# Weight matrices of a decoder block cut in halves over the input features, with two places for them in SBUF, on one core

## The chip, the core and the metric

The kernel runs on one core of a Trainium2 chip. The metric is the time of the whole program on the device, in microseconds (us); lower is better. TensorE is called PE here, VectorE DVE, ScalarE ACT, GpSimd POOL and SyncE SP; PEld is TensorE's weight load. SP issues nearly all transfers from HBM.

## What is computed

One decoder block for 256 tokens of width 1024, all in float32. Cut to what matters here:

```python
u    = rms_norm(x, norm1_g)
proj = u @ w_in                                   # 1024 -> 4608 = 9 groups of 512 columns
y_conv = conformer_conv(proj[:, :1024], ...)      # a*sigmoid(g), 31-tap causal filter per channel,
                                                  # layer_norm, silu, @ w_conv_out
y_attn = attention(q, k, v) @ w_attn_out          # 8 heads of 64, one block of 256 keys, ALiBi
g      = sigmoid(proj[:, 2560:] + b_gates)
h      = x + (g[:, :1024] * y_conv + g[:, 1024:] * y_attn) @ w_out
u2     = rms_norm(h, norm2_g)
# top 4 of 32 experts for each token; per expert e:
hh  = u2[tok] @ w_up_gate[e] + b_up_gate[e]       # 1024 -> 2048, 8 MiB of weights
act = clamped_swiglu(hh)
out = h + gates * (act @ w_down[e] + b_down[e])   # 1024 -> 1024, 4 MiB of weights
```

The weights of 32 experts, 12 MiB each, are most of the 433 MB that a run moves.

## The kernel before

**Dense part.** The thirteen matrices of 2 MiB (`stream` at L277: nine groups of 512 columns of `w_in`, numbered 0 to 8, then 9 `w_attn_out`, 10 `w_conv_out`, 11 and 12 the two column halves of `w_out`) pass through three places in SBUF, `slots` (L91): the upper half of DOWN_ODD and the two halves of DOWN_EVEN. Matrix i uses place i % 3. These arrays, and UP_EVEN and UP_ODD, later hold expert weights; `fp32r` pieces, gates and attention tiles lie in them too, so the first experts' weights can only be loaded piece by piece, as parts of these arrays come free.

Each product is made of three matmuls (`product3`, L1117): the operands are split into a high and a low part. ACT writes the high part of a weight matrix (`weights_high`, L548, 128x2048 elements, half a matrix each time), DVE the low part by subtraction (`weights_low`, L752), PE waits for the low part (`split`, L1125). For matrices 0 to 10 the two halves are halves of the columns, for 11 and 12 of the input features; the transfer is whole in each case. Groups 2, 3 and 4 (queries, keys, values; `token_group`, L1162) go as 256-column matmuls, 96 a group; groups 5 to 8 (gates; `channel_group_bank`, L1128) as 24 matmuls to each of four channel blocks, and after each 24 of them `between(i)` (L1235), with i = 0 to 15, puts a step of attention: scores of heads 2c and 2c+1 at i = 2, 4, 6, 8; the transpose of head h's probabilities at i = h + 5; the product with the values at i = 7, 9, 11, 13. Scores c at i = 2 + 2c wait for DVE to have read the scores before (`nmx_ready`, L1199).

**Orders written out by hand.** ACT goes through a loop of its own with i = 0 to 15 (L604): at odd i the copy of a gate bank (`gate_bank`, L595, waits until PE filled it), at i = 2, 4, 6, 8 a weight half of groups 7 and 8, at i = 12 both halves of matrix 9; and at each i, in this order, exp of head i-3, scaling of head i-4, the copy of the transposed head i-5 and, at i = 7, 9, 11, 13, `ao_hi`, the copy of an attention result (L644). DVE has the 31 filter taps (`taps`, L771, four instructions to a tap of all channels) laid between its other work: low parts of groups 3 to 6, then for each head the reading of its scores (L836), a reciprocal, a few taps, weights, and at head 4, 6, 8 `attention_low` (L821), which waits for `ao_hi`. Both engines run strictly in this order.

**SP's queue.** Its order is written out too (L363 to L407). The load of matrix i waits until PE has used matrix i-3 (`used`, L332). Two pieces of experts 0 and 1 go between the matrices, the rest when the dense part ends; the last of them at L407.

**Experts.** Two sets of buffers (up and down, even and odd) alternate. For each tile of 32 tokens of an expert PE does the up product (L1428, 64 instructions), the scatter of the tile before (L1412), the gather of the next one, and the down product (L1465, 32 instructions). SP refills the first half of `up` when `up_done[0]` comes, the second half at `up_done[1]`, and `down` at `down_done`, 4 MiB each (`fetch_up` L416, `fetch_down` L432); only the third expert's up weights come in five pieces, the first two of 1 MiB (`fetch_up_sooner`, L423), the first as soon as the first expert's first row block is used. The last expert's down weights come in four pieces of 1 MiB (`fetch_last_down`, L440). After the last down product ACT and DVE form `ys` (L708, L1082) in two column halves, PE scatters them, ACT copies the sums out and the result is stored.

Of the kernel before, what the change touches and what calls it, by code (L numbers as in the profile page):

```python
# [14 lines left out]
F32 = mybir.dt.float32  # L15
# [3 lines left out]
ALU = mybir.AluOpType  # L19
# [41 lines left out]
def hybrid_block(nc, x, norm1_g, w_in, b_gates, conv_dw, conv_dw_b, conv_ln_g, conv_ln_b, w_conv_out,  # L61
# [3 lines left out]
    with ctx:  # L65
# [162 lines left out]
        def sems(names):  # L228
# [5 lines left out]
        slot_in = [sem(f"slot_in{i}") for i in range(3)]  # L234
# [3 lines left out]
        last_in = [sem(f"last_in{c}") for c in range(4)]  # L238
# [28 lines left out]
        up_done = [sem(f"up_done{c}") for c in range(UPS)]  # L267
        down_done = [sem(f"down_done{c}") for c in range(DOWNS)]
# [8 lines left out]
        stream = [(win[:, :, 512 * i:512 * i + 512], slots[i % 3].rearrange("p (k n) -> p k n", k=KD))  # L277
                  for i in range(GROUPS)]
        ATT_W, CONV_W, OUT_W = GROUPS, GROUPS + 1, GROUPS + 2
        stream.append((w_attn_out.rearrange("(k p) n -> p k n", p=P),  # L280
                       slots[ATT_W % 3].rearrange("p (k n) -> p k n", k=KC)))
        stream.append((w_conv_out.rearrange("(k p) n -> p k n", p=P),
                       slots[CONV_W % 3].rearrange("p (k n) -> p k n", k=KC)))
        wout = w_out.rearrange("(k p) n -> p k n", p=P)
        for half in range(2):
            stream.append((wout[:, :, 512 * half:512 * half + 512],
                           slots[(OUT_W + half) % 3].rearrange("p (k n) -> p k n", k=KD)))

        def w_parts(i):
            k = stream[i][1].shape[1]  # L290
            return [t[:, :].rearrange("p (k n) -> p k n", k=k) for t in (w_hi[i % 2], w_lo[i % 3])]

        def half_of(i, w, b):
            if i >= OUT_W:
                return w[:, b * KD // 2:(b + 1) * KD // 2, :]
            n = w.shape[2] // 2
            return w[:, :, b * n:(b + 1) * n]

        def arrived(eng, i):
            eng.wait_ge(slot_in[i % 3], 16 * (i // 3 + (1 if i % 3 else 0)))  # L300
# [33 lines left out]


        @block.sync
        def _(sp):
# [25 lines left out]
            for i, (src, dst) in enumerate(stream):  # L363
                if i == OUT_W + 1:
                    sp.wait_ge(cv_lo, 2)
                    load_up_rows(1, 3, 4, 1)
                if i >= 3:
                    used(sp, i - 3)
                if i == 0:
                    for c in range(4):  # L370
                        sp.dma_start(dst[:, 2 * c:2 * c + 2, :], src[:, 2 * c:2 * c + 2, :]).then_inc(g0_in[c], 16)
# [1149 lines left out]
```

## Time and profile before

| | |
|---|---|
| median of 3 runs (lowest to highest) | 1086.45 us (1086.24 to 1086.50) |
| profiled execution, its own time | 1085.77 us |
| its span, first to last instruction | 1084.0 us |
| PE busy | 896.8 us (83%), 6997 matmuls |
| DVE, ACT busy | 438.6 us (40%), 253.7 us (23%) |
| mean DMA rate over the span | 399 GB/s, 432.98 MB |
| mean granted TensorE clock | 0.92 |

Busy shares are means over a dense part of some 193 us and an expert part of some 880 us that have different limits, so they say little of either. The profile also gives each engine's busy share in 40 slices; the stretch of a slice is 27.1 us. A wait is put down to what ended it. A matmul's duration is from its issue to its modelled end; matmuls overlap, so the distance between two starts tells what one costs.

### The profile page before, as it was taken

How to read it: one execution, taken by the hardware profiler on the slowest of the kernel's cores; microseconds unless marked ns; L12 is line 12 of the kernel's file. 1: busy time of each engine (PE TensorE's matmuls, PEld its weight loads, DVE VectorE, ACT ScalarE, POOL GpSimd, SP SyncE). 2: the span in 40 equal slices, each digit the busy share in tenths (PEclk: the TensorE clock that was granted, in tenths of full speed). 3: DMA queues.
4: the chain of work that ended last, by engine and by line, in shares of the span. 5: the costliest groups of instructions: out<-in, count | busy, mean ns of one | idle time of the engine just before them, and what ended most of it. 6: DMA issues, size and time to landing. Idle time of an engine off the chain costs nothing.

```text
span 1084.0 us, 18803 instructions
## 1 busy us (share of the span) xinstructions
PE 896.8 (83%) x6997; PEld 412.4 (38%) x6998; DVE 438.6 (40%) x1106; ACT 253.7 (23%) x409; POOL 6.3 (1%) x37
## 2 busy tenths in 40 slices
PE   7999999995667669699956999977995956997666
PEld 7998997421112123133312333322331311332222
DVE  5998885432222124234422344431442312443222
ACT  4667753121111002122211122220121201212111
POOL 2000000000000000000000000000000000000000
PEclk9999999997787879899988899998998988998878
DMA  8574589999999999999999999999999999999996
GB/s 282 203 271 156 219 343 424 408 436 433 428 433 434 429 432 434 430 432 432 433 430 433 432 429 433 434 428 433 435 428 432 437 428 430 437 428 432 435 429 281
DMA packets 30647, 432.98 MB, mean 399 GB/s; under 512 B 2725, under 2 KB 3137, under 8 KB 16288
## 3 DMA queue, kind: packets, MB, share of 16 engines
q1 hardware_dynamic: 29640, 431.83, 94.2%
q10 hardware_dynamic: 984, 0.82, 0.2%
q8 instruction: 17, 0.28, 0.1%
q14 instruction: 6, 0.05, 0.0%
HBM read 431.59 MB, written 1.05 MB: 399 GB/s over the span
## 4 chain that ended last, share of the span: by engine, by line
PE 61%; DMA 30%; another core or an unknown queue 6%; DVE 1%; ACT 1%; SPq 0%; issue 0%; ACTq 0%; DVEq 0%
PE bank L1428 25%; DMA up_even<-in_w_up_gate 13%; PE bank L1122 12%; PE bank L1465 11%; DMA down_even<-in_w_down 8%; DMA up_odd<-in_w_up_gate 4%; DMA down_odd<-in_w_down 4%; PE bank L1412 3%; PE bank L1374 3%; PE bank L1346 3%; DMA down_even<-in_w_in 1%; PE bank L1442 1%; PE bank L1440 1%; DVE w_lo L755 1%
## 5 line engine op out<-in xcount | busy, mean ns | idle before, releaser
L1428 PE MATMUL bank<-up_even,reg_r 128*32 128x512 f32 x1472 | 198.3, 695 | 78.3 <-DMA up_even<-in_w_up_gate 78.3
L1428 PE MATMUL bank<-up_odd,reg_r 128*32 128x512 f32 x1408 | 182.9, 674 | 79.2 <-DMA up_odd<-in_w_up_gate 79.2
L1082 DVE SCALAR_TENSOR_TENSOR ys<-bank,gslot,ys 64x512 fp32r<-64x512 f32 x90 | 67.4, 749 | 228.7 <-ACT ys L708 227.3
L1428 PEld LDWEIGHTS bank<-up_even,reg_r 128*32 128x32 f32 x1472 | 52.1, 125 | 220.6 <-issue 134.7
L708 ACT ACTIVATE ys<-bank,gslot 64x512 fp32r<-64x512 f32 x90 | 61.4, 683 | 315.5 <-PE bank L1465 314.4
L1428 PEld LDWEIGHTS bank<-up_odd,reg_r 128*32 128x32 f32 x1408 | 48.3, 122 | 210.9 <-issue 122.6
L702 ACT ACTIVATE reg_m<-reg_m 128x256 f32<-128x256 f32 x45 | 18.8, 418 | 428.3 <-DVE reg_m L1061 428.3
L1465 PE MATMUL bank<-down_odd,reg_r 128*32 128x512 f32 x704 | 81.6, 605 | 11.3 <-DMA down_odd<-in_w_down 11.3
L1061 DVE TENSOR_SCALAR reg_m<-bank 128x256 f32<-128x256 f32 x45 | 19.1, 425 | 173.6 <-PE bank L1428 173.6
L1465 PE MATMUL bank<-down_even,reg_r 128*32 128x512 f32 x736 | 83.7, 595 | 5.8 <-DMA down_even<-in_w_down 5.8
L702 ACT ACT_TABLE_LOAD x45 | 57.7, 1283 | 3.2 <-issue 2.4
L1412 PE MATMUL bank<-ys,hotT 128*128 128x512 f32 x184 | 55.5, 422 | 0.8 <-DVE ys L1082 0.7
L1374 PE MATMUL bank<-bup,sel 128*128 128x512 f32 x92 | 51.8, 645 | 0.0
L1122 PE MATMUL bank<-u_hi,w_hi 128*128 128x256 f32 x176 | 51.1, 290 | 0.2 <-DVE w_lo L755 0.2
L1122 PE MATMUL bank<-u_lo,w_hi 128*128 128x256 f32 x176 | 49.7, 283 | 0.0
L1122 PE MATMUL bank<-u_hi,w_lo 128*128 128x256 f32 x176 | 49.7, 283 | 0.0
L1346 PE MATMUL bank<-reg_h,reg_r 128*32 128x256 f32 x736 | 49.2, 385 | 0.0
L779 DVE SCALAR_TENSOR_TENSOR up_odd<-up_odd,reg_m 128x256 f32<-128x256 f32 x120 | 48.8, 478 | 0.0
L957 DVE TENSOR_SCALAR sel<-quarter_of,pick 128x128 f32<-128x128 f32 x46 | 13.0, 283 | 86.8 <-PE bank L1428 86.8
L947 DVE TENSOR_SCALAR reg_r<-iota,pos,st 128x32 f32 (+1 forms) x92 | 23.4, 298 | 61.2 <-issue 61.1
L1412 PEld LDWEIGHTS bank<-ys,hotT 128*128 128x128 f32 x184 | 30.9, 188 | 44.9 <-issue 38.8
L1465 PEld LDWEIGHTS bank<-down_odd,reg_r 128*32 128x32 f32 x704 | 20.8, 111 | 69.0 <-issue 48.1
(257 smaller groups left out, 1045.1 us busy)
## 6 DMA issues: line engine op xcount, KB each, us to landing
up_odd<-in_w_up_gate SPq DMA_DIRECT2D x30, 4096.0 KB, 47.2
up_even<-in_w_up_gate SPq DMA_DIRECT2D x28, 4096.0 KB, 40.2
down_even<-in_w_down SPq DMA_DIRECT2D x15, 4096.0 KB, 42.0
down_odd<-in_w_down SPq DMA_DIRECT2D x14, 4096.0 KB, 46.9
down_even<-in_w_in SPq DMA_DIRECT2D x6, 2048.0 KB, 9.1
up_even<-in_w_up_gate SPq DMA_DIRECT2D x6, 2048.0 KB, 14.2
down_odd<-in_w_down SPq DMA_DIRECT2D x8, 1024.0 KB, 31.9
up_odd<-in_w_up_gate SPq DMA_DIRECT2D x3, 2048.0 KB, 9.0
```

Source lines behind the costliest of these rows:

```text
L702: nc.scalar.activation(ACT_B, ACT_A, ACT.Sigmoid, scale=ALPHA).then_inc(sigm_ready, 1)
L708: nc.scalar.activation(ys[0:64, half, :], YB[r, :], ACT.Identity, scale=gslot[r, :]).then_inc(y_high, 1)
L779: ins = nc.vector.scalar_tensor_tensor(cv[:, c, :], tap, dwT[:, c, w:w + 1], cv[:, c, :], ALU.mult, ALU.add)
L947: nc.vector.tensor_scalar(hot[:, m, :], slot, pos[:, m, e], st[:, 6 + m:7 + m], ALU.is_equal, ALU.mult).then_inc(hot_built, 1)
L1061: nc.vector.tensor_scalar(ACT_A, UP[:, 0:256], LIMIT, None, ALU.min).then_inc(clip_ready, 1)
L1082: nc.vector.scalar_tensor_tensor(ys[64:P, half, :], YB[r, :], gslot[0:64, :], ys[0:64, half, :].bitcast(F32), ALU.mult, ALU.subtract).then ...
L1122: ins = mm(o, lhs(a, k), rhs(b, k), start=(k == 0 and i == 0), stop=(k == n - 1 and i == 2))
L1346: ins = mm(o[q * SLOTS:(q + 1) * SLOTS, 0:256], hot[:, m, :], hx[:, m, 256 * q:256 * q + 256], start=(m == 0), stop=(m == MT - 1))
L1374: mm(UP[:], sel[:], bup[:], start=True, stop=False, skip_group_check=True)
L1412: ins = mm(acc[2 * m + half][:], hotT[:, m, :], ys[:, half, :], start=False, stop=False, skip_group_check=True)
L1428: ins = mm(UP[q * SLOTS:(q + 1) * SLOTS, :], XT[:, k, :], up_columns(a, k, q), start=False, stop=(k == KD - 1), skip_group_check=True)
L1465: ins = mm(YB[row:row + SLOTS, :], actT[:, r, :], down[a][:, r, half * 512:(half + 1) * 512], start=(r < 2), stop=(r >= KD - 2), skip_grou ...
```

## The change

- Places: matrix 0 stays in the upper half of DOWN_ODD; all others alternate between the two halves of DOWN_EVEN. Once matrix 0 is used, two pieces of expert weights go out at once: 2 MiB of expert 1's down weights into the place that is free now (new), and the 2 MiB of expert 0's up weights that went with group 5.
- Every matrix from 1 on comes in two halves of 1 MiB with a semaphore each (`half_in`). For `w_in` from group 2 on and `w_out` the halves are over input features, for matrices 9 and 10 over columns. Half b of matrix i is loaded when half b of matrix i-2 has been used (`half_used`; for matrices 1 and 0, when the whole has been).
- Queries, keys and values: `half_products`, 512-column matmuls, 48 a group. Gates: `channel_group`, 12 matmuls to each of four channel blocks for the first half of the features, then again for the second; `between` still after each 24. A bank of two blocks is full after 72 and 96 of the 96 matmuls, not after 48 and 96.
- ACT: gate banks at i = 2, 3, 6, 7, 10, 11; weight halves of groups 7 and 8 at i = 2, 4, 7, 9. DVE: low parts of group 3 come after the first three taps and later.
- The first experts' weights are loaded in another order at the end of the dense part, expert 0's down weights in four pieces.
- Last expert: the second half of the up weights comes in four pieces of 1 MiB, the last fourth of the down weights in two column halves; each is waited for alone. In every tile the last two row blocks of the down product are ordered by column half, and `ys` of the first half waits for its own half only (`down_left`).

```diff
+        def place(i):
+            return 1 + (i - 1) % 2 if i else 0
+        def half_used(eng, i, b):
+            if b == 1 or i < 2:
+                used(eng, i)
+            elif i < GROUPS:
+                eng.wait_ge(first_half_used, i - 1)
+            elif i < OUT_W:
+                full(eng, (U_ATT, U_CONV)[i - ATT_W] + 1)
...
+            def load_half(i, b):
                 if i >= 3:
+                    half_used(sp, i - 2, b)
+                sp.dma_start(w_half(i, b)[2], half_source(i, b)).then_inc(half_in[(i - 1) % 2][b], 16)
...
+            for i in (1, 2):
+                for b in range(2):
+                    load_half(i, b)
+            used(sp, 0)
+            load_down(1, 2, 4, 1)
+            load_up(0, 3, 0)
+            for i in range(3, CONV_W):
+                for b in range(2):
+                    load_half(i, b)
...
+            def fetch_last_up(a, e, items):
+                n = 2 * FF
+                src = w_up_gate[bass.ds(e, 1), :, :].rearrange("e (p k) n -> p (e k n)", k=KD)
+                sp.wait_ge(up_done[0], items)
+                sp.dma_start(up_part(a, 0, UPK * n), src[:, 0:UPK * n]).then_inc(up_in[a][0], 16)
+                sp.wait_ge(up_done[1], items)
+                for c in range(UPK):
+                    sp.dma_start(up_part(a, UPK + c, n), src[:, n * (UPK + c):n * (UPK + c + 1)]).then_inc(last_up[c], 16)
...
             for i in range(16):
-                if i % 2 == 1 and i < 13:
-                    gate_bank((i - 1) // 2, ACT.Identity)
+                if i % 4 >= 2 and i < 12:
+                    gate_bank(2 * (i // 4) + i % 2, ACT.Identity)
...
-                if i in (2, 4, 6, 8):
-                    b = i // 2 - 1
+                if i in (2, 4, 7, 9):
+                    b = (2, 4, 7, 9).index(i)
                     weights_high(7 + b // 2, b % 2)
...
-                act.wait_ge(down_done[DOWNS - 1], n + 1)
                 act.wait_ge(hotT_ready, n + 2)
                 act.wait_ge(scattered, n + 1)
-                for half in range(2):
+                for half, done in enumerate((down_left, down_done[DOWNS - 1])):
+                    act.wait_ge(done, n + 1)
...
                 dve.wait_ge(a_ready, b + 1)
-                taps(0, 3 if b == 0 else 1, (0, 1) if b == 0 else (2, 3))
-                weights_low(3, b)
-            taps(1, 3, (2, 3))
+                taps(0, 3, (2 * b, 2 * b + 1))
 
             early_taps = 17
-            taps(3, 7)
+            taps(3, 4)
+            weights_low(3, 0)
+            taps(4, 5)
+            weights_low(3, 1)
+            taps(5, 7)
...
+            def half_products(o, lhs, rhs, b, clear, ks=range(KD // 2)):
+                for k in ks:
+                    for i, (x, y) in enumerate(((0, 0), (0, 1), (1, 0))):
+                        ins = mm(o, lhs(x, k), rhs(y, k), start=(clear and k == 0 and i == 0),
+                                 stop=(b == 1 and k == KD // 2 - 1 and i == 2), skip_group_check=True)
+                return ins
...
-                        ins = product3(bank[u % 4][:, b * T:(b + 1) * T], lambda a, k: u_r[a][:, k, m * P:(m + 1) * P],
-                                       lambda a, k: w[a][:, k, b * T:(b + 1) * T], KD)
+                        ins = half_products(bank[u % 4][:], lambda a, k: u_r[a][:, 4 * b + k, m * P:(m + 1) * P],
+                                            lambda a, k: w[a][:, k, :], b, b == 0)
...
             for i in range(5, GROUPS):
-                for b in range(2):
-                    slot = 4 * (i - 5) + 2 * b
-                    channel_group_bank(i, b, lambda: between(slot))
-                    between(slot + 1)
+                channel_group(i, lambda n: between(4 * (i - 5) + n))
```

## Rows read from the trace of the kernel before

**Rows 1.** Windows: each engine's busy time; last PE clock, DMA share, GB/s.
```profile
0.00:140.00 140.00, 133.50 (x1068) 128.02 (x1070) 115.21 (x220) 92.08 (x192) 5.51 (x35) 1.00 0.64 231
144.00:146.00 2.00, 1.49 (x12) 1.52 (x13) 2.00 (x4) 2.00 (x2) 0.00 (x0) 1.00 0.14 29
160.00:1060.00 900.00, 729.94 (x5690) 260.99 (x5688) 296.97 (x852) 148.25 (x200) 0.77 (x2) 0.91 1.00 431
```

**Rows 2.** Timeline of SP: start us, length us, line, transfer, count.
```profile
37.37 12.06 SPq L378 DMA_DIRECT2D down_even<-in_w_in  x2
179.83 4.04 SPq L359 DMA_DIRECT2D down_odd<-in_w_down  x2
194.07 6.82 SPq L428 DMA_DIRECT2D up_even<-in_w_up_gate  x5
```

**Rows 3.** Transfers issued from 145.0, 183.5, 194.07 (two), 194.96; all: KB, us to landing.
```profile
up_odd<-in_w_up_gate SPq DMA_DIRECT2D x1, 1024.0 KB, 5.3
down_odd<-in_w_down SPq DMA_DIRECT2D x1, 1024.0 KB, 16.1
up_even<-in_w_up_gate SPq DMA_DIRECT2D x2, 1024.0 KB, 8.8
up_even<-in_w_up_gate SPq DMA_DIRECT2D x1, 1024.0 KB, 9.6
down_even<-in_w_in SPq DMA_DIRECT2D x6, 2048.0 KB, 9.1
```

**Rows 4.** PE: 24 matmuls of 256 columns (chain); two of 512, six apart (timeline).
```profile
106.45 2.87 PE bank L1122 x24
162.23 0.39 PE L1122 MATMUL bank<-w_hi,u_hi 128*128 128x512 f32 x1
163.59 0.39 PE L1122 MATMUL bank<-w_hi,u_hi 128*128 128x512 f32 x1
```

**Rows 5.** Timeline of DVE: start, length, line, tiles, count, idle before.
```profile
35.91 2.28 DVE L755 TENSOR_TENSOR w_lo<-down_odd,w_hi 128x2048 fp32r<-128x2048 f32 x1
65.82 2.29 DVE L755 TENSOR_TENSOR w_lo<-down_even,w_hi 128x2048 fp32r<-128x2048 f32 x1 [0.68 <-ACT w_hi L554]
83.21 0.28 DVE L836 CUSTOM_DVE_ANT_0 reg_r<-up_odd,bank 128x128 f32<-128x128 f32 x1
87.48 0.09 DVE L836 DVE_READ_ACCUMULATOR2_ANT nmx<- 128x1 f32 x1
104.02 0.42 DVE L823 TENSOR_TENSOR ao_lo<-bank,ao_hi 128x256 fp32r<-128x256 f32 x1 [1.39 <-ACT ao_hi L644]
```

**Rows 6.** Timeline of PE: the scores of heads 2, 4 and 6, and the last product with values.
```profile
89.01 0.49 PE L1201 MATMUL bank<-up_odd 64*128 64x128 f32 x4
96.64 0.49 PE L1201 MATMUL bank<-up_odd 64*128 64x128 f32 x4 [0.41 <-DVE nmx L836]
105.05 0.49 PE L1201 MATMUL bank<-up_odd 64*128 64x128 f32 x4
124.04 0.44 PE L1220 MATMUL bank<-up_odd 128*64 128x128 f32 x4
```

**Rows 7.** Timeline of ACT: the first attention copy, a weight half, the last transposed head.
```profile
103.61 0.38 ACT L644 ACTIVATE ao_hi<-bank 128x256 fp32r<-128x256 f32 x1
103.87 1.92 ACT L554 ACTIVATE w_hi<-down_even 128x2048 fp32r<-128x2048 f32 x1
122.40 0.51 ACT L639 ACTIVATE up_odd<-bank 128x384 f32<-128x384 f32 x1
```

**Rows 8.** The chain that ended last, two pieces after 1064 us: start, length, what.
```profile
1064.88 5.20 PE bank L1428 x32
1072.78 3.49 PE bank L1465 x31
```

**Rows 9.** Window 1072 to 1076, columns as in rows 1.
```profile
1072.00:1076.00 4.00, 4.00 (x48) 1.15 (x40) 1.73 (x5) 0.00 (x0) 0.00 (x0) 1.00 0.24 98
```

**Rows 10.** The page, section 5: ACT's instructions for `ys`, count, busy us, mean ns.
```profile
L708 ACT ACTIVATE ys<-bank,gslot 64x512 fp32r<-64x512 f32 x90 | 61.4, 683 | 315.5 <-PE bank L1465 314.4
```

More of the change, by code:

```diff
@@ L276, in hybrid_block @@
         win = w_in.rearrange("(p k) n -> p k n", k=KD)
-        stream = [(win[:, :, 512 * i:512 * i + 512], slots[i % 3].rearrange("p (k n) -> p k n", k=KD))
-                  for i in range(GROUPS)]
         ATT_W, CONV_W, OUT_W = GROUPS, GROUPS + 1, GROUPS + 2
[L280 to L283, printed above, removed]
+        watt = w_attn_out.rearrange("(k p) n -> p k n", p=P)
@@ L284, in hybrid_block @@
+        wconv = w_conv_out.rearrange("(k p) n -> p k n", p=P)
         wout = w_out.rearrange("(k p) n -> p k n", p=P)
-        for half in range(2):
[L286 to L297, printed above, removed]
@@ new lines, in w_whole, with w_half, w_split @@
+        def w_whole(i):
+            return [t.rearrange("p (k n) -> p k n", k=KD) for t in (w_hi[i % 2][:, :], w_lo[place(i)][:, :], slots[place(i)])]
+        def w_half(i, b):
+            return [t[:, 2048 * b:2048 * b + 2048].rearrange("p (k n) -> p k n", k=4)
+                    for t in (w_hi[i % 2], w_lo[place(i)], slots[place(i)])]
+        def w_split(i, b):
+            if i < 2:
+                return [t[:, :, 256 * b:256 * b + 256] for t in w_whole(i)]
+            return w_half(i, b)
@@ L551, in weights_high @@
                         act.wait_ge(g0_in[c], 16)
-                else:
-                    arrived(act, i)
-                nc.scalar.activation(half_of(i, w_parts(i)[0], b), half_of(i, stream[i][1], b), ACT.Identity).then_inc(w_hi_ready, 1)
+                elif i == 1:
+                    for part in range(2):
+                        arrived(act, i, part)
+                else:
+                    arrived(act, i, b)
+                hi, _, w = w_split(i, b)
+                nc.scalar.activation(hi, w, ACT.Identity).then_inc(w_hi_ready, 1)
             weights_high(0, 1)
@@ L564, in _ @@
                                      ACT.Identity).then_inc(bank_free[u % 4], 1)
+            for b in range(2):
                 weights_high(2, b)
@@ L571, in _ @@
                                      ACT.Sigmoid).then_inc(bank_free[u % 4], 1)
+            for b in range(2):
                 weights_high(3, b)
@@ L816, in _ @@
             taps(12, 13)
[L817 to L819 removed]
+            weights_low(6, 0)
+            taps(13, 15)
+            weights_low(6, 1)
+            taps(15, early_taps)
             def attention_low(c):
@@ L1179, in out_product @@
                     claim(u)
-                ins = product3(bank[u % 4][:], lambda a, k: u_r[a][:, k, m * P:(m + 1) * P], lambda a, k: w[a][:, k, :], KD,
-                               range(first, end), before)
+                for k in range(first - 4 * b, end - 4 * b):
+                    if before:
+                        before(4 * b + k)
+                    ins = half_products(bank[u % 4][:], lambda a, k: u_r[a][:, 4 * b + k, m * P:(m + 1) * P],
+                                        lambda a, k: w[a][:, k, :], b, b == 0, (k,))
                 if end == KD:
```

160 lines of the change are left out of this document (98 added, 62 removed).

## Prediction

> **What bounds the kernel now.** I read the windows first, then SP's queue with the landings of its transfers, then the timelines of PE, DVE and ACT around attention, and last the end of the chain. In the windows the reader is to see two kernels in one: up to 140 us DMA is busy 64% of the time and PE 133.5 of 140 us, from 160 to 1060 us DMA is busy all the time at 431 GB/s [rows 1]. The expert part is bound by transfers, so the end moves only if the stream of expert weights moves as a whole or if what follows its last byte gets shorter. Two clocks set where the stream stands. One is the backlog of experts 0 and 1: its last piece goes out at about 183.5 us, the second of the two of [rows 2], and lands 16.1 us later, at 199.6 [rows 3]. The other is PE's first tile, which releases the first row block of UP_EVEN at 194.07 [rows 2]. The two refills of 1 MiB issued at 194.07 and about 194.96 took 8.8 on average, the second 9.6, so the first took 8.0 and landed at 202.1 [rows 3]. Into an idle queue (at 145 us, DMA share 0.14 [rows 1]) 1 MiB took 5.3 [rows 3]. The refill lost 2.7 us behind the backlog: PE's dense part can now end 2.7 us later before the stream notices, and a shorter dense part is worth nothing unless the backlog ends sooner too.
>
> **The early 2 MiB.** The piece of expert 1's down weights that goes out at 25 us leaves the end of the dense part. At 431 GB/s it is 2.1 MB or 4.9 us. DMA has that time early, where its queue is idle over a third of the time. So the backlog lands near 194.7, if it isn't held up by the new releases; SP's queue before the experts has one matrix half after another in it, but each is issued before the one that PE waits for. With a release later than 194 the backlog is then gone, and the stream stands at (release + 5.3) against 202.1: its shift is D - 2.7 us, D being how much later than 194.07 the first release comes, and not under -4.9.
>
> **D, first part: matmuls.** 24 matmuls of 256 columns take 2.87 us, 0.120 each; six of 512 take 1.36 us, 0.227 each [rows 4]. Groups 2 to 4 go from 288 of the one to 144 of the other: 34.5 against 32.6 us, -1.9 us on PE. Groups 5 to 8 keep 96 matmuls of 256 each, only in another order: 0.
> By the Trainium skill (TensorE: Matmul & The Clock Gate, section Back-to-back issue gap) a stream with weight loads sustains 131 ns for 512 columns, which would make it -15.7 us instead. The row disagrees for these fp32r matmuls, and with either figure PE then waits for the same scores, as follows.
>
> **D, second part: DVE is late for attention.** The low part of group 3's first half now fills DVE's gap at 35.91 while ACT and PE finish group 1 [rows 5]. After the change that half is issued at 37.4, when group 1 is used [rows 2], in place of 25.4. The 4 MiB of expert weights queued at 25.4 take 9.8 us behind a matrix that lands at 26.5, so the queue is idle again at 36.5. I take 5.5 us for the half (5.3 for 1 MiB in long rows; a whole matrix of 2 MiB takes 9.1, the upper bound [rows 3]): it lands at 42.9, ACT's part ends at 44.8. DVE has by then done its three taps and the fourth (42.7) and waits 2.1 us. So DVE reaches the scores not at 83.21 but at 83.21 - 1.3 (its four old waits there, the last and longest of 0.68 [rows 5]) + 2.2 (the half that moved behind 38) + 2.1 = 86.2, and has read those of head 1 not at 87.5 [rows 5] but at 90.4. Scores of head 2, which wait for that, start on PE at 89.01 today [rows 6], would be due at 87.1, and come at 90.4: +1.4. Everything PE saved is lost and more. At 96.64 PE waits 0.41 for DVE today; that wait goes, for DVE's own waits for exp, which lie between, shrink as it gets later: +1.0.
>
> **Third part: ACT's place at i = 7.** The weight half of group 8 moves from i = 6 and 8 to 7 and 9. At i = 7 it stands behind a gate bank that PE fills at the end of slot 7 and before the exp, the scaling, the copy and `ao_hi`, which now comes at 103.61 [rows 7]. It adds its 1.8 us (1.92, less the overlap with the next) there: 103.6 + 1.0 + 1.8 = 106.4. Behind `ao_hi` DVE's `attention_low` waits (104.02, [rows 5], it waits for it already), behind this the reading of head 5's scores, ready some 1.0 us later, and for that PE's scores of head 6, at 105.05 now with no slack [rows 6]: 107.8, D = +2.75.
> **Fourth part: the second half of matrix 9.** It may go out only when group 7 is used whole, two slots (24 matmuls and a step of attention each, some 7.3 us together) before 124.04, so at 116.7 + 2.75 = 119.5; today it waits for group 6, some 16 us sooner. It lands at 125.0; ACT's 1.9 us and the copy of the last transposed head (0.5 [rows 7]) stand in order behind it: 127.4. PE's last product with values, at 124.04 now [rows 6], is due at 126.8: +0.55. D = +3.3. Its lower end is -1.9, if ACT and DVE have slack that I don't see; the upper, with every such half at 9.1, is worked out below.
> Later loads (matrices 10 to 12) have 3 us and more between landing and use by the same count, covered by the convolution's norm and its matmuls; their cover gone, each costs what it lands late. Splitting costs SP 13 more issues, hidden by its waits; zero. `down_left` in the other tiles lies beside a full DMA queue; zero.
> Stream: 3.3 - 2.7 = +0.6 us.
>
> **The tail.** Now the last second half of `up` lands whole, and its 32 instructions run from 1064.88 for 5.20 us [rows 8], after its first three row blocks have long been there. With four pieces only the last block is left (8 of 32, 1.3 us or, at the slow clock, 1.8): PE is 3.4 us earlier. Then the down weights bind: in the window from 1072 they move 98 GB/s over 4 us, 0.39 MB, so the last byte comes at about 1073 and its landing up to 0.8 us later [rows 9]. The down product ends at 1076.27 [rows 8]. After: landing 1073.8, then half of the last fourth (4 of 32 instructions of 3.5 us, 0.45): 1074.3, so 2.0 us sooner. `ys` of the first half is made while the second is computed: 0.7 us more, an ACT instruction of L708 (683 ns [rows 10]). I take 2.6; bounds 0 (PE at the low clock from 1065 on, as it is in part now, and late for every piece) and 2.7.
> The Trainium skill (DMA: Bandwidth & Descriptors, section Bandwidth) asks for at least 1 MiB a transfer and gives 1 MB 341 against 425 GB/s for 16 MB. By it 8.4 MB in pieces would take 4.9 us more than whole, an estimate from that page, and the tail would lose. Here the last pieces of experts 0 and 1 and the first refills, 1 MiB each, lie in the window with DMA at 431 GB/s [rows 1], so I hold it unlikely; it is a rival.
>
> **Sum.** 1085.77 (profiled; span 1084.0 and 1.8 around it) + 0.6 - 2.6 = 1083.8. The median of the runs is 0.7 over the profiled one: **1084.4 us**, -0.19%. A measurement of this kernel can tell about 0.2%, 2.2 us, from no change.
>
> **Rivals.**
> 1. *Attention keeps its time* (0.27). PE busy 133.5 of 140 us speaks for slack elsewhere; scores at 105.05 without slack speak against it. D from -1.9 to +1.5, shift -4.6 to -1.2, with the tail: 1079.2 to 1082.7; middle 1081.
> 2. *Each half lands as late as a whole matrix now, slower than before* (0.11). The place is every load that may go out only when half of the matrix two before it is used. 9.1 in place of 5.5 adds 3.6 at group 3 (and so at head 2's scores) and 3.6 at matrix 9: D = 10.5, shift +7.8, less 2.6: 1091.6. It decides from D = 7.5 on, halves of 7.6 us. For it: transfers now take 9.1 in a dense part where the queue isn't full. Against: 5.3 for the same bytes.
> 3. *The tail gives nothing* (0.08). PE is at the low clock after waits and the down product follows the pieces no closer than now: 1087.1.
> 4. *Pieces move slower than whole transfers* (0.04). A matrix of 2 MiB takes 9.1 us, 4.2 over its bytes at 431 GB/s; if a tenth of that were lost between any two of the last expert's nine pieces, +3.8 us, less 2.6: 1088.3. Against it: the window at 431 GB/s.
>
> **Chances and range.** My forecast has 0.5, its own range 1082.8 to 1086.2 (D from 1.7 to 4.3, tail 1.3 to 2.7). It lies at the edge: 0.23 of it is faster by over 0.2% (under 1084.3), 0.27 within. Rival 1 is faster. Rivals 2 and half of 4 are slower, 3 and the other half within. Faster 0.50, within 0.37, slower 0.13. The range from 1080.0 to 1088.0 leaves out the fast end of rival 1 and most of 2 and 4.
>
> **What would show it.** PE's groups 2 to 4 take 32.6 us, not 34.5. DVE waits near 43 for `w_hi`. PE waits about 3 us for `nmx` before head 2's scores and 1.8 before head 6's. The first release comes at 197 to 198; the transfer that it starts lands 5 to 6 us later, not 8. At the end PE's last up block takes under 2 us from its landing, and the store comes some 10 us after the last DMA read, not 11 to 13. Wrong if PE has no wait at those scores, if the release comes before 195, or if the last 1 MiB pieces land over 3 us apart.

## The result

The changed kernel takes 1087.6 us (median of 21 runs, 1083.85 to 1090.81); the kernel before, run beside it, 1086.03 (21 runs, 1084.89 to 1086.80). The ratio is 1.0014, 95% interval 1.0008 to 1.0020: slower by 0.14%, 1.5 us, where 1084.4, faster by 0.19%, was forecast. The profiled execution took 1087.26 us with a span of 1085.5. One execution of `between_up` below took 1405.94 us at a mean granted clock of 0.557; it stands in no ratio here.

Windows of the changed kernel, as [rows 1]: the dense part moves 222 GB/s, not 231, and the expert part is bound by transfers as it was.

```profile
0.00:140.00 140.00, 127.42 (x891) 116.84 (x893) 112.81 (x218) 90.79 (x190) 5.51 (x35) 0.99 0.62 222
160.00:1060.00 900.00, 730.30 (x5689) 266.61 (x5691) 301.22 (x855) 149.00 (x201) 0.77 (x2) 0.91 1.00 430
```

SP's timeline of the changed kernel, as [rows 2]: the last piece of experts 0 and 1, and the first release, at 198.01 where it was 194.07, so D = 3.94.

```profile
187.59 0.33 SPq L380 DMA_DIRECT2D down_odd<-in_w_down  x1
198.01 7.27 SPq L460 DMA_DIRECT2D up_even<-in_w_up_gate  x5
```

Landings of the changed kernel, as [rows 3]: the first half at 37.15, the piece from 187.59 (landed at 200.3; 199.6 before), the first refill from 198.01 (landed at 204.9; 202.1 before).

```profile
down_even<-in_w_in SPq DMA_DIRECT2D x1, 1024.0 KB, 5.1
down_odd<-in_w_down SPq DMA_DIRECT2D x1, 1024.0 KB, 12.7
up_even<-in_w_up_gate SPq DMA_DIRECT2D x1, 1024.0 KB, 6.9
```

DVE's timeline of the changed kernel, as [rows 5]: its wait for the half that comes later now (1.76), its first and second scores, and its long wait for `ao_hi`.

```profile
44.24 2.29 DVE L806 TENSOR_TENSOR w_lo<-down_even,w_hi 128x2048 fp32r<-128x2048 f32 x1 [1.76 <-ACT w_hi L603]
85.33 0.28 DVE L889 CUSTOM_DVE_ANT_0 reg_r<-up_odd,bank 128x128 f32<-128x128 f32 x1
89.60 0.08 DVE L889 DVE_READ_ACCUMULATOR2_ANT nmx<- 128x1 f32 x1
107.52 0.42 DVE L876 TENSOR_TENSOR ao_lo<-bank,ao_hi 128x256 fp32r<-128x256 f32 x1 [5.17 <-ACT ao_hi L695]
```

PE's timeline of the changed kernel, as [rows 6]: the scores of heads 2, 4 and 6 and the last product with values.

```profile
89.74 0.49 PE L1284 MATMUL bank<-up_odd 64*128 64x128 f32 x4 [2.79 <-DVE nmx L889]
98.33 0.49 PE L1284 MATMUL bank<-up_odd 64*128 64x128 f32 x4
108.54 0.49 PE L1284 MATMUL bank<-up_odd 64*128 64x128 f32 x4 [1.75 <-DVE nmx L889]
128.24 0.44 PE L1303 MATMUL bank<-up_odd 128*64 128x128 f32 x4 [0.63 <-ACT up_odd L690]
```

The same timeline behind head 2's scores: two neighbours 0.21 us apart, and two of the first that are 0.12 to 0.13 apart again. The granted clock is 0.50 in the window from 91.5 to 93.5 us, the lower of the two levels (1.2 and 2.4 GHz), and 0.83 over 90 to 100 us. Fourteen matmuls at 0.213 instead of 0.120 cost 1.3 us, beside the 2.79 us of the wait itself.

```profile
91.19 0.41 PE L1218 MATMUL bank<-u_hi,w_lo 128*128 128x256 f32 x1
91.40 0.41 PE L1218 MATMUL bank<-u_hi,w_hi 128*128 128x256 f32 x1
...
93.96 0.29 PE L1218 MATMUL bank<-u_hi,w_hi 128*128 128x256 f32 x1
94.09 0.28 PE L1218 MATMUL bank<-u_lo,w_hi 128*128 128x256 f32 x1
```

PE's timeline of the changed kernel at the end, as [rows 8]: the last block of the up product, then two pieces of the down product. From its second piece on the down product waits for DMA each time; the last landing is at 1077.6.

```profile
1067.67 1.06 PE L1512 MATMUL bank<-up_odd,reg_r 128*32 128x512 f32 x8 [0.91 <-DMA up_odd<-in_w_up_gate]
1075.13 1.06 PE L1549 MATMUL bank<-down_odd,reg_r 128*32 128x512 f32 x8 [1.43 <-DMA down_odd<-in_w_down]
1077.64 1.05 PE L1549 MATMUL bank<-down_odd,reg_r 128*32 128x512 f32 x4 [0.23 <-DMA down_odd<-in_w_down]
```

**A ledger of bytes.** Where a stream is bound by transfers its lateness can be counted: the rates of 20 us windows from 0 on, summed to 300 us. The kernel before has moved 98.6 MB by then, the changed one 97.7; 0.9 MB at 431 GB/s are 2.1 us. By 180 us it was already 0.56 MB behind, although its 2 MiB went out early: from 100 to 130 us it moved 3.5 MB where the kernel before moved 5.8. The early transfer was given back by later ones: in the kernel before matrix 10 goes out at 116.74 and matrix 11 at 130.90; in the changed one their first halves go out at 127.64 and 141.71, because with two places each waits for the product of a later matrix. Some of the rest goes where the backlog of experts 0 and 1 ends and the refills begin: in 196 to 200 us the changed kernel moves 315 and 207 GB/s, the one before 288 and 364.

```profile
196.00:198.00 2.00, 2.00 (x25) 0.85 (x26) 0.87 (x5) 0.38 (x1) 0.00 (x0) 1.00 0.79 315
198.00:200.00 2.00, 2.00 (x24) 0.71 (x20) 0.00 (x0) 0.12 (x1) 0.00 (x0) 1.00 0.68 207
```

The same two windows of the kernel before:

```profile
196.00:198.00 2.00, 2.00 (x24) 0.70 (x20) 0.64 (x4) 0.51 (x1) 0.00 (x0) 1.00 1.03 288
198.00:200.00 2.00, 2.00 (x21) 0.62 (x14) 0.79 (x4) 0.00 (x0) 0.00 (x0) 1.00 0.99 364
```

### The profile page after: what moved, and what is told of

Its sections match the earlier page's. It is cut to its first block, busy times and chain, and to the rows that moved or that the text cites. A ratio compares the mean times of both kernels' runs of the same rounds, so it can differ in the third digit from the quotient of the medians.

```text
span 1085.5 us, 18539 instructions
## 1 busy us (share of the span) xinstructions
PE 895.0 (82%) x6853; PEld 408.1 (38%) x6854; DVE 438.3 (40%) x1106; ACT 254.3 (23%) x409; POOL 6.3 (1%) x37
## 3 DMA queue, kind: packets, MB, share of 16 engines
HBM read 431.59 MB, written 1.05 MB: 399 GB/s over the span
## 4 chain that ended last, share of the span: by engine, by line
PE 53%; DMA 33%; DVE 5%; another core or an unknown queue 5%; SPq 3%; ACT 1%; issue 1%; ACTq 0%; DVEq 0%
PE bank L1512 22%; PE bank L1549 11%; DMA down_odd<-in_w_down 10%; DMA down_even<-in_w_down 8%; DMA up_even<-in_w_up_gate 8%; DMA up_odd<-in_w_up_gate 4%; PE bank L1218 4%; PE bank L1494 3%; PE bank L1456 3%; PE bank L1175 3%; PE bank L1428 3%; DVE up_odd L829 2%; DVE w_lo L806 2%; DMA down_even<-in_w_in 2%; SPq L486 1%
## 5 line engine op out<-in xcount | busy, mean ns | idle before, releaser
L1512 PE MATMUL bank<-up_even,reg_r 128*32 128x512 f32 x1472 | 194.6, 684 | 78.8 <-DMA up_even<-in_w_up_gate 78.8
L1512 PE MATMUL bank<-up_odd,reg_r 128*32 128x512 f32 x1408 | 185.4, 681 | 73.2 <-DMA up_odd<-in_w_up_gate 73.2
L806 DVE TENSOR_TENSOR w_lo<-down_even,w_hi 128x2048 fp32r<-128x2048 f32 x24 | 54.5, 2287 | 10.4 <-ACT w_hi L603 10.4
L603 ACT ACTIVATE w_hi<-down_even 128x2048 fp32r<-128x2048 f32 x24 | 45.7, 1914 | 23.5 <-DMA down_even<-in_w_in 18.4
L1549 PEld LDWEIGHTS bank<-down_even,reg_r 128*32 128x32 f32 x736 | 21.7, 109 | 65.4 <-issue 51.8
```

The lines of the kernel that those rows point to most:

```text
L603: nc.scalar.activation(hi, w, ACT.Identity).then_inc(w_hi_ready, 1)
L806: nc.vector.tensor_tensor(lo, w, hi.bitcast(F32), ALU.subtract).then_inc(w_lo_ready, 1)
L1512: ins = mm(UP[q * SLOTS:(q + 1) * SLOTS, :], XT[:, k, :], up_columns(a, k, q), start=False, stop=(k == KD - 1), skip_group_check=True)
L1549: ins = mm(YB[row:row + SLOTS, :], actT[:, r, :], down[a][:, r, half * 512:(half + 1) * 512], start=(r < 2), stop=(r >= KD - 2), skip_grou ...
```

## The experiments

Ratios are to the kernel before in the same series of runs, with their 95% intervals.

### 1. The tail alone, the dense part alone

`tail_alone` is the kernel before with `fetch_last_up`, `fetch_last_down`, the order of the down product and the waits of `ys` by halves taken from the change; `dense_alone` is the change with those four taken back.

> The kernel before with the change's tail alone (last expert's up weights in four pieces, last fourth of its down weights by column half, ys by halves). Theory (the tail gives back 1.7 us, the dense part costs 3.2): no change up to 1000 us, the last second half of up is used 3 to 4 us sooner, span 1.5 to 2.0 us shorter than the 1084.0 of before, ratio about 0.9984. Rival (small pieces move slower and the tail loses): last landing later by 1 us or more, ratio 1.000 or above.

> The changed kernel with the tail of the kernel before. Theory: the first refill is released at 198.0, the whole stream of expert weights runs 3.2 us behind before to the end, span 1087.2, ratio 1.0030. Rival (the loss comes from the pieces of the last expert, not from the dense part): span within 1 us of before, ratio 1.000 to 1.001.

`tail_alone`: 1084.94 us, ratio 0.9988 (0.9979 to 0.9997). `dense_alone`: 1089.15 us, 1.0023 (1.0014 to 1.0033). The tail gives 1.3 us, half of its forecast; the dense part costs 2.5 us, where 0.6 was forecast. The two add up to the change within their intervals (1.2 against 1.5 us).

### 2. ACT's order

```diff
-                if i in (2, 4, 7, 9):
-                    b = (2, 4, 7, 9).index(i)
-                    weights_high(7 + b // 2, b % 2)
+                if i in (2, 4):
+                    weights_high(7, i // 2 - 1)
                 if i == 12:
-                    for b in range(2):
-                        weights_high(ATT_W, b)
+                    weights_high(ATT_W, 0)
...
                     ... ao_hi of this i ...
+                if i in (7, 9):
+                    weights_high(8, i // 2 - 3)
+                if i == 13:
+                    weights_high(ATT_W, 1)
```

> The changed kernel with ACT's weight halves of group 8 moved behind the attention work of i = 7 and 9, and the second half of matrix 9 behind that of i = 13. Theory (ACT's order makes PE wait 1.75 us for head 6's scores and 0.63 before the last product with values): both waits go, scores of head 6 at 106.8 instead of 108.5, first release at 195.5 to 196.5 instead of 198.0; the stream follows by 0.5 to 2 us (ratio to before 1.0000 to 1.0008). Rival (PE waits there for DVE's own lateness): the wait for head 6's scores stays over 1 us. Rival (the backlog of experts 0 and 1 binds): the release comes sooner and the refill lands at 204 to 205 all the same, ratio 1.0014.

1084.63 us, ratio 0.9989 (0.9979 to 0.9999), 2.7 us under the change. The profile shows only part of that: the first release comes at 197.16, 0.85 us sooner and not 1.5 to 2.5, and the span is 1.1 us shorter (this execution took 1086.17, 1.5 over the median). PE's timeline of this kernel, scores of heads 2, 4 and 6: the wait before head 6's is gone, as the third part of the prediction has it, and that before head 2's is not.

```profile
89.85 0.80 PE L1286 MATMUL bank<-up_odd 64*128 64x128 f32 x4 [3.04 <-DVE nmx L891]
99.81 0.49 PE L1286 MATMUL bank<-up_odd 64*128 64x128 f32 x4
108.22 0.49 PE L1286 MATMUL bank<-up_odd 64*128 64x128 f32 x4
```

### 3. DVE on time, and where the 2 MiB go

`dve_sooner` loads group 3 in place of matrix 0 at 25.7 us and moves the early 2 MiB behind group 5's halves; DVE gets three more taps of two channels into its gap.

```diff
-            load_down(1, 2, 4, 1)
+            for b in range(2):
+                load_half(3, b)
...
                 if i == 5:
+                    load_down(1, 2, 4, 1)
```

> The changed kernel with group 3 loaded into the free place of matrix 0 as soon as that is used (the 2 MiB of expert 1's down weights wait until group 3 is used, at 58), and with three more taps of two channels in DVE's gap at 35. Theory (DVE late by 2 to 3 us makes PE wait 2.8 us for head 2's scores, and the clock that falls behind that wait costs 1.3 more): the wait falls under 1 us, no matmuls of 0.213 us spacing behind it, scores of head 4 at 95 to 96.5 instead of 98.3; ACT's place at i = 7 still costs, so the release comes at 196 to 197. Rival (the early 2 MiB is what holds the stream where it is): moving it from 24 to 58 us makes the refill land later than 204.9 in spite of the earlier release.

1089.73 us, ratio 1.0032 (1.0021 to 1.0042): worse, the release is at 201.63, and head 2's scores wait 3.37 us, where under 1 was expected. Transfers from 59.42 (the 2 MiB) and 64.45 (the half behind them) of this kernel, as [rows 3], and ACT's timeline there:

```profile
down_odd<-in_w_down SPq DMA_DIRECT2D x1, 2048.0 KB, 10.0
down_even<-in_w_in SPq DMA_DIRECT2D x1, 1024.0 KB, 9.9
```

```profile
74.33 1.91 ACT L609 ACTIVATE w_hi<-down_even 128x2048 fp32r<-128x2048 f32 x1 [6.06 <-DMA down_even<-in_w_in]
```

The half behind the 2 MiB takes 9.9 us, not 5, and ACT waits 6.06 us for it: it lands at 74.35, 4.9 us after the 2 MiB (69.4). Bytes that nobody waits for held back bytes that PE needed. `dve_on_time` has the 2 MiB behind the first half of matrix 10 (`w_conv_out`) instead, at 126.70 us:

> The change with VectorE's group 3 loaded in place of matrix 0 (no second-place wait), VectorE's gap at 36 us filled with taps, and the 2 MiB of a later expert, which dve_sooner had put ahead of a critical half, moved behind all halves of groups 4 to 9, where the queue is two thirds idle. Theory A (VectorE's lateness is the cause of the 2.8 us wait of head 2's scores): VectorE's low part of group 3 at 41.7 us, no wait of SP's kind near 64 to 76 us as dve_sooner had (6.1 us of ScalarE), head 2's scores wait less than 1 us, TensorE's spacing stays at 0.120 us behind them. ScalarE is as late as before, so head 6's scores still start at 108 to 109 with a wait that grows to 3 to 5 us, and the first release comes 0 to 1.5 us sooner than 198.0: 1086 to 1087.5 us, ratio 1.000 to 1.0015. Rival B (the wait at head 2 is the only one that counts): release at 194 to 195, about 1084 us, ratio 0.998. Rival C (the group's data, not VectorE's order, is late whatever is done): wait of 2.5 us or more, ratio 1.0014 or above.

1088.22 us, ratio 1.0016 (1.0007 to 1.0025). Head 2's and 6's scores wait 2.7 us together (4.5 in the change) and head 6's start at 105.67, 2.9 us sooner. But this is lost again before attention ends. Head 6's wait is 1.75 us as in the change; there the clock stayed at 1.00, here it is 0.50 in the window behind, and fourteen matmuls are 0.213 apart (1.3 us):

```profile
108.00:110.00 2.00, 2.00 (x11) 2.00 (x11) 2.00 (x6) 1.60 (x1) 0.00 (x0) 0.50 0.01 4
```

Then PE waits 1.42 us for ACT's copy of the last transposed head, so that the last product with values starts at 127.67, only 0.6 us before the change's. From there to the release it is 69.8 to 70.0 us in the kernel before, the change and `act_late`, and 71.7 here, with waits of 1.05 and 0.23 us in the first `w_out` products: the 2 MiB are in the way in their new place too. The release is at 199.4, and rival B and theory A's 0 to 1.5 us are both off: nothing was gained. Both edits together, `both_fixed`:

> dve_on_time and act_late together: VectorE on time, ScalarE's weight halves of group 8 behind the attention work, group 9's second half behind i=13. Theory A (two waits in a row, each hiding the other): neither head 2's nor head 6's scores wait more than 1 us, first release at 192.5 to 194.5, refill 8 us (the backlog is then unfinished) and landed by 202, which is 3 us sooner than in the change; with the tail's -1.7 that makes 1087.1 - 3 to 4 = 1083 to 1084 us, ratio 0.997 to 0.9985. Rival B (the clock falls anyway, or the attention is held by something else): release at 196 or later, 1084.6 as act_late has it or above.

1086.19 us, ratio 1.0003 (0.9994 to 1.0012). Of the waits for scores 1.3 us are left. The last product with values starts at 123.35, 4.9 us before the change's, where DVE's edit alone gave 0.6 and ACT's alone 1.0 (127.22): each engine's lateness hid the other's. The branch products start at 130.4, 0.7 us before those of the kernel before. But the release comes at 197.5, 74.2 us behind that product and not 70: theory A is wrong behind attention. The 2 MiB go out at 123.86, behind the first half of `w_conv_out`, and hold back the conv and out weights there; PE's timeline shows the wait, and again half the clock behind it (512 columns 0.43 apart, then 0.23; granted clock 0.77 over 156 to 160 us):

```profile
157.93 0.58 PE L1227 MATMUL bank<-w_hi,u_hi 128*128 128x512 f32 x1 [2.36 <-DVE u_lo L973]
158.31 0.63 PE L1227 MATMUL bank<-w_lo,u_hi 128*128 128x512 f32 x1
158.74 0.63 PE L1227 MATMUL bank<-w_hi,u_lo 128*128 128x512 f32 x1
...
162.34 0.39 PE L1227 MATMUL bank<-w_hi,u_hi 128*128 128x512 f32 x1
162.57 0.40 PE L1227 MATMUL bank<-w_lo,u_hi 128*128 128x512 f32 x1
```

So `both_between` issues them between the halves of matrix 9 (`w_attn_out`), at 109.8 us, when the queue is idle two thirds of the time and the next half is 7 us off:

```diff
             for i in range(4, CONV_W):
                 for b in range(2):
+                    if (i, b) == (ATT_W, 1):
+                        load_down(1, 2, 4, 1)
                     load_half(i, b)
```

> both_fixed, with its 2 MiB issued between the two halves of group 8 (about 109 us, queue a third busy) and not at 123.86 behind the first half of group 9, where it held back the halves of the conv and out weights (VectorE waited 3.8 us for ScalarE's w_hi at 152, TensorE 2.4 us, its clock fell). Ledger theory: release at 193 to 194, at or before the kernel before's 194.07; bytes by 300 us 98.5 to 99.0 MB (before 98.58); with the tail's 0.6 to 1.2 us: 1084.0 to 1085.3, ratio 0.998 to 0.999. Rival (the halves themselves cost the out part as much): release at 196 or later, bytes by 300 us at 97.8, 1085.5 to 1086.5, ratio 1.000.

**1082.95 us, ratio 0.9975 (0.9966 to 0.9984)**: faster than the kernel before by 2.7 us and than the change by 4.2. SP's timeline of this kernel, the first release, and the windows around it:

```profile
194.04 7.26 SPq L467 DMA_DIRECT2D up_even<-in_w_up_gate  x5
```

```profile
192.00:194.00 2.00, 2.00 (x25) 0.85 (x27) 0.87 (x5) 0.38 (x1) 0.00 (x0) 1.00 0.77 307
194.00:196.00 2.00, 2.00 (x24) 0.69 (x20) 0.00 (x0) 0.11 (x1) 0.00 (x0) 1.00 0.66 164
```

The release is where it was before the change, 70.0 us behind the last product with values, and the ledger stands at 99.3 MB by 300 us. Against `tail_alone` (0.9988) the mended dense part gains 1.4 us, which is at the edge of what these runs can tell. The remaining hole in the queue at the hand-over is there for the next change: (431-307) and (431-164) GB/s over 2 us each are 0.78 MB, 1.8 us.

### 4. What the early 2 MiB are worth

`early_gone` is the change with them put back behind the backlog.

> The change, with its one early piece (the second half of expert 1's down weights, 2 MiB, issued at 25.7 us) put back behind all other pieces of the backlog, where it is issued at about 184 us. Ledger theory (the time follows from the bytes that the queue has moved by 200 us, at 431 GB/s): 2 MiB are 4.9 us of the queue; the backlog then ends at 205 instead of 200.3, the first refill waits behind it, no share of the queue is lost at 198 to 202 (0.4 MB less lost, 1 us), so the stream is 3.5 to 4.5 us later: 1087.3 + 3.5 to 4.5 = 1091 to 1092 us, ratio 1.005. Rival (the first release sets the stream, as the shift of +3.9 there and +3.1 behind it suggests; the early piece only fills the gap): 1087 to 1088, ratio 1.001 to 1.002.

1092.68 us, ratio 1.0058 (1.0045 to 1.0072), 4.8 us over the change: as the ledger theory has it, and the prediction's 4.9 us for these bytes. Its profiled execution is the slowest of its five, 1095.81: its first release comes at 201.20, 3.2 us after the change's, and part of its 4.5 MB deficit is that execution's own. So the size rests on the medians. The refill now takes 11.1 us behind the backlog, and the queue moves 410, 451 and 389 GB/s from 196 to 202 us.

### 5. How much later the first release may come

The kernel before, with 2 or 5 more calls of `seed(0)` (each two matmuls of 512 columns) on PE ahead of the tables.

```diff
+            for j in range(5):
+                seed(0)
             pe.wait_ge(tab_ready, 1)
```

> The kernel before with 2.1 us of extra matmuls on TensorE ahead of the tables (the work that leads to the first release). Theory of the prediction (2.7 us of slack between first release and the backlog of the first experts' weights): release at 196.2, refill shortened to 6, landed at 202 as before: no change, ratio 0.9995 to 1.0005. Rival (what is behind the first release only shrinks with it, because later releases shift with it too, as the change's +3.9 to +3.1 suggests): +1.0 to +2.1 us, ratio 1.001 to 1.002.

> The kernel before with 5.3 us of extra matmuls at the same place. Theory of the prediction: slack of 2.7 us is used up, +2.6 us, ratio 1.0024. With the refill into an idle queue taking 6.9 us as in the change: slack 8.0 - 6.9 = 1.1, +4.2 us, ratio 1.0039. With no slack at all: +5.3, ratio 1.0049.

`delay2`: ratio 1.0003 (0.9994 to 1.0012), release 2.8 us later, some of which is that execution's own. `delay5`: 1.0015 (1.0006 to 1.0024), release at 197.46, 3.4 later and not 5.3. Time rises by 1.6 us for 3.4: the slack is 1.8 us, between 0.8 and 2.8 by the interval of the ratio, with the shift of the release taken from one execution each. That holds the forecast's 2.7 at its edge and rules out "no slack". Windows of `delay5` around its release:

```profile
196.00:198.00 2.00, 2.00 (x25) 0.73 (x25) 0.62 (x4) 0.28 (x1) 0.00 (x0) 1.00 0.19 75
198.00:200.00 2.00, 2.00 (x24) 0.62 (x20) 0.36 (x3) 1.12 (x1) 0.00 (x0) 1.00 0.88 262
```

### 6. The parts of the tail

`tail_up`: the kernel before with the up weights' four pieces alone. `tail_cols`: with the column halves alone. `between_up`: `both_between` without the column halves.

> The kernel before with one half of the change's tail: the last second half of the up weights in four pieces, the last down weights as before (four pieces of 1 MiB). If the up pieces are what pays: PE's last up block is over before the last down piece has landed at 1073.8 and the down product, bound by the landing, ends at about 1074.8 instead of 1076.3: -1.2 to -1.5 us, ratio 0.9987. If the column halves are what pays: ratio 0.9995 or above.

> The kernel before with the other half of the tail: the last fourth of the down weights in two column halves. In tail_alone the last of them landed at 1075.6, 1.7 us later than the last whole piece did before (1073.8), with the stream at the same place, and 13 GB/s still moved in 1074 to 1076. Theory (the column halves, cut in lines of 2 KB, end later by about what they save): without the up pieces PE is late anyway, its down product ends at 1076.3 as before, the first half's ys is 0.7 us sooner: -0.3 to -0.7 us, ratio 0.9994 to 0.9997. Rival (they are what pays): -1.2 us, 0.9989.

> both_between with the up pieces alone, without the column halves. both_between had 0.9975. If the column halves' late landing costs more than the halved work gives: 0.9965 to 0.997; if they pay: 0.998; if they cancel: 0.9975.

`tail_up`: ratio 1.0000 (0.9992 to 1.0009). `tail_cols`: 0.9995 (0.9986 to 1.0004). `between_up`: 0.9984 (0.9975 to 0.9993), against 0.9975 with the column halves. The intervals overlap, so that the column halves pay once PE is early enough is likely and not shown; what speaks against my idea that they cost what they save is that `tail_alone`, with both, has 0.9988. What the up pieces bring is seen in `tail_up`, in PE's last waits:

```profile
1065.41 1.06 PE L1440 MATMUL bank<-up_odd,reg_r 128*32 128x512 f32 x8 [1.42 <-DMA up_odd<-in_w_up_gate]
1072.86 1.06 PE L1477 MATMUL bank<-down_odd,reg_r 128*32 128x512 f32 x8 [1.42 <-DMA down_odd<-in_w_down]
1075.31 1.06 PE L1477 MATMUL bank<-down_odd,reg_r 128*32 128x512 f32 x8 [1.38 <-DMA down_odd<-in_w_down]
```

PE's up product ends 3.6 us sooner (1066.5, not 1070.1), 3.4 forecast, and its down product at 1076.4 as before: the last whole piece lands only at 1075.3. Nor did it land at 1073.8 in the kernel before. There it is issued at 1021.14 and takes 53.6 us, to 1074.7; with its last 8 instructions (1.06 us) behind that landing, the down product could have ended at 1075.8 at best, 0.5 us before it did. Its transfer, as [rows 3], and the windows before:

```profile
down_odd<-in_w_down SPq DMA_DIRECT2D x1, 1024.0 KB, 53.6
```

```profile
1072.50:1073.00 0.50, 0.50 (x12) 0.16 (x8) 0.50 (x4) 0.00 (x0) 0.00 (x0) 1.00 0.59 246
1073.00:1073.50 0.50, 0.50 (x12) 0.16 (x8) 0.47 (x2) 0.00 (x0) 0.00 (x0) 1.00 0.47 197
1073.50:1074.00 0.50, 0.50 (x12) 0.20 (x8) 0.26 (x1) 0.00 (x0) 0.00 (x0) 1.00 0.12 49
```

The rate doesn't stop at once, it thins out: the last bytes move up to 1074.0, and the landing is 0.7 us behind them. In `tail_up` they thin out further, to 16 GB/s in 1074.0 to 1074.5 and in 1074.5 to 1075.0 (a DMA share of 0.04, less than one of 16 engines), and the landing is again 0.7 us behind the last window with 41 GB/s (1074.4 to 1074.6). Why the last engines are late there is not shown.

### 7. The bias matmuls behind the last tile

`best` is `both_between`, `tail_nobias` is `tail_alone`, each without `next_bias()` behind the last tile's down product (the bias of a tile that doesn't exist is left out).

> both_between without the bias matmuls behind the last tile's down products (left out: the bias of a tile that doesn't exist; no output depends on it). In the change's last chain 1.06 us of bias matmuls (1078.69) stand between the last down products and the scatter's matmuls for the end. If they are on the path: 0.5 to 1.0 us below both_between, ratio 0.9970 to 0.9985. Rival (their place is taken by ScalarE's and the output's steps): equal to both_between within 0.2 us.

> The kernel before with the change's tail and without those bias matmuls. tail_alone had 0.9988; if the 1.06 us is on the path, 0.998 to 0.9983 (1083.9 to 1084.2 us); rival: 0.9988 as it was.

`best`: 1082.76 us, 0.9973 (0.9961 to 0.9984; 7 runs). `tail_nobias`: 0.9988 (0.9979 to 0.9997). Both medians are as with the bias, but the intervals are as wide as what was looked for. The trace decides for the rival: from the start of the last four down matmuls to the end of PE's last instruction it is 3.37 us in `tail_alone` and 3.36 in `tail_nobias`. The chain of `tail_nobias` shows that ACT's and DVE's `ys` take the bias's place:

```profile
1074.35 1.08 PE bank L1482 x4
1075.43 0.02 issue
1075.45 0.69 ACT ys L723
1076.14 0.02 issue
1076.17 0.76 DVE ys L1097
```

**The ledger over all kernels.** Bytes by 300 us are sums of the 20 us windows; "late" is the difference to 98.6 MB at 431 GB/s; "span" the span less 1084.0, of the same profiled execution.

| kernel | MB by 300 us | late, us | span, us |
|---|---|---|---|
| without the change's tail | | | |
| dense_alone | 97.0 | +3.7 | +3.8 |
| delay2 | 97.7 | +2.1 | +2.3 |
| delay5 | 97.8 | +1.9 | +1.3 |
| with it | | | |
| tail_alone | 98.7 | -0.4 | -0.6 |
| the change | 97.7 | +2.1 | +1.5 |
| act_late | 97.8 | +1.9 | +0.4 |
| dve_on_time | 97.1 | +3.5 | +3.2 |
| both_fixed | 97.7 | +1.9 | +0.5 |
| dve_sooner | 96.1 | +5.8 | +4.6 |
| early_gone | 94.1 | +10.5 | +10.1 |
| both_between | 99.3 | -1.6 | -2.8 |
| with a part of it, or without the bias | | | |
| tail_up | 98.7 | -0.3 | +0.2 |
| tail_cols | 98.9 | -0.8 | 0.0 |
| tail_nobias | 98.8 | -0.5 | -2.2 |
| best | 97.8 | +1.7 | +0.4 |
| between_up | 99.3 | -1.6 | +0.7 |

The span follows the ledger within 0.6 us without the tail, and stands 0.2 to 1.5 us under it with the whole tail (1.3 and 1.7 without the bias). With the up pieces alone it stands over it: 0.5 us in `tail_up` and 2.3 in `between_up`. `between_up` and `both_between` have moved the same bytes by 1060 us, but the last landing is at 1075.8 in the one and 1073.4 in the other: from 1072 to 1075.2 `between_up` moves 16 to 66 GB/s. A sum over 16 engines doesn't see one of them that ends late.

## Why the prediction was wrong

The chain of reasons up to the first release was right. The step from there to the stream failed, the tail's last landing was misread, and D was a little short; together they turned -2.0 us into +1.5.

- *Matmuls*: right. Groups 2 to 4 run from 36.96 to 69.62 us, 32.7 (32.6 forecast).
- *DVE late for attention*: right in place and size. Wait of 1.76 for `w_hi` near 44 (2.1), first scores read from 85.33 (86.2), head 2's scores at 89.74 (90.4). Not forecast: the half clock behind the wait, 1.3 us.
- *ACT's place*: right. Head 6's scores at 108.54 (107.8); experiment 2 took the wait away. Its median is 2.7 us lower, of which the profile accounts for about 1. The last product with values at 128.24 (127.4).
- *D*: 3.94 for 3.3, **+0.6 us**.
- *The backlog near 194.7 and the refill into an idle queue*: this step failed. I let the early 2 MiB end the backlog 4.9 us sooner "if it isn't held up by the new releases", and judged that each half is issued before PE waits for it. PE's need was the wrong test. From 130 us the queue is nearly always full, and what stands ahead of that is when the releases let bytes go: all of them come D later, and with two places matrices 10 and 11 go out some 11 us later than with three (first halves). The last piece of the backlog went out at 187.59, not 183.5. The backlog landed at 200.3, the refill took 6.9 us and not 5.3: **+1.6 us**. Experiment 4 shows that the 2 MiB were worth their 4.9 us all the same; experiment 5, that the slack I read off the landings is nearly right as long as the backlog stays where it is.
- *The tail*: -1.3 us for -2.6, **+1.3 us**. The up pieces did to PE what I said; this step failed at the landing of the last down piece. I put the last byte at 1073 and the landing at 1073.8, by the mean rate of [rows 9]; the bytes moved up to 1074.0 and the piece landed at 1074.7. So the old down product was already within 0.5 us of being bound by it, not 2.0, and the up pieces alone give nothing. The 0.8 us between last byte and landing was right (0.7). The Trainium skill (DMA: Bandwidth & Descriptors, section Anatomy of one DMA) says of transfers that GpSimd issues that about 2.0 us are fixed, whatever the size, and that most of that is the confirmation behind the last byte. For SP's queue the runs bear out the first half: 1 MiB into an idle queue took 5.3 us [rows 3], 2.9 more than its bytes at 431 GB/s. They do not bear out the second: 0.7 us are seen behind the last byte.

The sum: -2.0 + 0.6 + 1.6 + 1.3 = +1.5. Rival 1 fell with the waits; rival 2's mechanism, halves that land as late as a whole matrix, came up in `dve_sooner` alone (9.9 us), not in the change (5.1). Rival 3 came closest to the result, with a tail that gave half of its forecast and a stream that was later than it said. Rival 4 isn't borne out: in the changed kernel the last pieces move at 418 GB/s from 1060 to 1072 us. Only the column halves may be a little slower: 391 GB/s from 1072 to 1074 at a DMA share of 1.00, some 0.2 us over their 1 MiB.

The chance of 0.13 for slower was too low for another reason: the refill (5.3) and the tail (2.6 of at most 2.7) were taken at their favourable ends, and they add.

That the refill's 6.9 us are due to the backlog ahead of it alone is argued from its landing at 200.3, not shown by a run that shifts nothing else. Nor is it shown why `both_between` stands 1.2 us under its ledger and `act_late` 1.5, when the tail by itself gives 0.2 to 1.3. No run cuts the matrices in halves and keeps three places, so what the two places cost by themselves is not shown either.

## What to carry to other kernels

When a kernel ends in a long stream bound by transfers, count bytes moved by a fixed time, and look at the last landing besides: a transfer moved early counts only if those behind it don't get later, and a change of buffers has to be followed through every release, not only to the engine that waits. Put a big transfer that nobody waits for where the queue is idle and no critical one follows within its length. When one of two engines is made punctual, look for the other: DVE's edit alone brought the end of attention 0.6 us forward, ACT's alone 1.0, both together 4.9. Against the kernel before, `act_late` and the tail alone stand at 0.9989 and 0.9988, and both edits with the transfer in a right gap at 0.9975.

## What was not expected of the hardware

- In the dense part a wait of PE of 2.1 to 3.9 us was followed by a stretch at half the clock each time: 14 matmuls at 0.213 us in place of 0.120 after 2.79 us; 512-column matmuls 0.43 apart, not 0.23, for 3.4 us after 2.36; a granted clock of 0.50 over 92 to 96 us after 3.04 (`act_late`), 3.37 (`dve_sooner`) and 3.92 (`early_gone`), and over 29 to 31 us after 2.09 (`best`). A wait of 1.75 us at the same place in the program left the clock at 1.00 in the change and halved it in `dve_on_time`, so the length of the wait alone doesn't decide; what does is not shown.
- The last bytes of the stream thin out over 2 us and more (197 and 49 GB/s in the last two half-microseconds in the kernel before, 16 in `tail_up`), and the landing is seen 0.7 us behind the last of them.
- Executions of one kernel differ by up to 7 us (1083.85 to 1090.81 for the change, 2.1 for `both_between`). The one profiled execution of `best`, 3.4 us over its median, was late from the start: PE waited 1.4 us for a piece of group 0 and 2.1 for group 1's low part.
